# Streaming encoder layer on one core: key turns of the differential heads moved from TensorE to VectorE and to transfers of 128-byte runs

## The chip, the cores and the metric

One core of one Trainium2 chip runs the whole program. The metric is the device time in microseconds (us); before the change it is 2366.03 us, the median of 3 runs (2365.64 to 2366.45).

## The reference, cut to what matters

One layer is computed for 320 tokens: 256 of a new prompt and 64 (the sample) of a stream that already has 512 cached tokens. All is fp32.

```
x += 0.5 * SwiGLU(RMSNorm(x))              # 2048 -> 5632 -> 2048
z  = RMSNorm(x) @ w_in                     # 8 column groups, among them q, k, v of 8 differential heads
k_all = concat(cache_k, k_new)             # sample: 512 cached + 64 new tokens; prompt: its own 256
p1, p2 = softmax(q1.k1 - bias), softmax(q2.k2 - bias)    # a head of 128 is two halves of 64
out_A = RMSNorm((p1 - lam * p2) @ v_all)
out_B = multi-head latent attention
x += concat(out_A, out_B) @ w_out
x += 0.5 * SwiGLU(RMSNorm(x)); y = RMSNorm(x)
outputs: y, and the new k, v and latents as [token, head, 128]
```

## The kernel before, in words

Activations lie transposed in SBUF: 128 features on the partitions, 320 tokens along the row. A weight matrix is handled in units of 1 MB (512 rows by 512 columns). SyncE (SP) loads a unit into one of four slots of `raw`; ScalarE (ACT) rounds it into `w_hi` (line 605), VectorE (DVE) writes the rest `w_lo = raw - w_hi` (line 1047), and TensorE (PE) runs 16 tiles of three matmuls each (lines 1617 to 1619). The load of unit n waits until `w_lo` of unit n - 4 is written (`load`, line 418). `w_hi` and `w_lo` have two slots each. So all engines walk through the same list of units, and each engine's program is a list in fixed order: an instruction that waits holds up all behind it on its engine.

The projection `z` has eight groups z0 to z7 of four units (units Z+0 to Z+31). z0, z1, z2 are q, k, v of heads 0 to 3 (half 0), z3, z4, z5 those of heads 4 to 7 (half 1). The work on heads is set between the units by hand, the same in both halves:

- After the first unit of z2 (or z5) PE turns the new keys from `D_KT` (feature by token) with 12 transposes against the identity (`turn_tokens`, line 1826) into three PSUM banks; ACT copies them to `D_KTOK` (`drain_job`, line 829), and GpSimd (POOL) stores them with three DMAs (line 550).
- After the second unit PE turns the cached keys, loaded token by feature into `D_CST` by one POOL DMA of 1 MB (line 567), with 16 transposes (`turn_cache`, line 1837); ACT copies them to `D_CKT`. POOL then clears `D_QD` (line 574), ACT fills it with the sample's queries (line 862).
- After the third unit PE computes the scores of the first head (`da_scores`, lines 1847 to 1853). After the fourth, PE runs the remaining scores, turns the values (line 1826 again; ACT copies them to `D_VTOK`), transposes probabilities (lines 1877 to 1881) and multiplies by the values (lines 1892 to 1897). The tiles of unit Z+12 are cut into this stretch in half 0. The softmax runs on DVE (lines 1355 to 1419) and ACT (line 836).

`D_CST` is also the room of the values before they are turned, and `D_QD` lies in it. The load of the cached keys waits until `mov_lo` is complete (`mov_lo_done`, written at line 1064) in half 0, and for `n_out` in half 1.

Of the kernel before, what the change touches and what calls it, by code (L numbers as in the profile page):

```python
# [29 lines left out]
P = 128  # L30
D = 2048
KT = D // P
SEQ = 256
DEC = 64
# [5 lines left out]
UC = 512  # L40
# [11 lines left out]
LAM_INIT = 0.2  # L52


JOB_CC, JOB_CTOK, JOB_KV = 20, 23, 26
DA_SCALE = HALF ** -0.5
MLA_SCALE = QKH ** -0.5
NEG = -1e30
# [50 lines left out]
F_GS, F_H, F_SQ, F_ACC, F_V, F_T = 6144, 7424, 8704, 9984, 11264, 11584  # L109
D_QT, D_KT, D_VTOK, D_CKT, D_CV, D_P, D_AT, D_P3, D_CST, D_O0 = (  # L110
    0, 1280, 2560, 4096, 6144, 8192, 11008, 12032, 12160, 14208)
D_VT, D_KTOK, D_O1, D_QD = D_CST, D_P, D_P, D_CST + 1280
M_QN, M_QR, M_KN, M_WUV, M_VM, M_KR, M_P, M_AT = 0, 2560, 3840, 5120, 7168, 10752, 11584, 12992
M_CQ, M_CKV, M_KRAW, M_SQ, M_V, M_Y, M_T, M_CTOK = 0, 3840, 4480, 4800, 6080, 6400, 6720, 11584
M_QABS, M_QRD = 14400, 14976
# [20 lines left out]
def build(nc, x_prompt, x_sample, cache_k, cache_v, cache_ckv, cache_kr,  # L136
# [6 lines left out]
    with ctx:  # L143
# [79 lines left out]
        job_ready = sem("job_ready")  # L223
        job_drained = sem("job_drained")

        qd_zero = sem("qd_zero")
        qd_set = sem("qd_set")
        scores_ready = sem("scores_ready")
# [116 lines left out]
        def job_bank(n):  # L345

            if n < JOB_CC:

                hf, m = n // 10, n % 10
                return scores_half(hf) + m % 4 if m < 7 else 4 * hf + (2, 3, 2)[m - 7]  # L350
            if n < JOB_CTOK:
                return (1, 4, 5)[n - JOB_CC]
            if n < JOB_KV:
                return n - JOB_CTOK
            hb, j = (n - JOB_KV) // JOB_HB, (n - JOB_KV) % JOB_HB
            return (4, 5, 6, 7, 3)[j] if j < J_K[2] else turned_half(HEADS + 2 * hb) + (0, 1, 2, 0)[j - J_K[2]]
# [44 lines left out]
        def block_of(w, r0, c0, width=UC):  # L401

            return w[0, bass.ds(r0, UK * P), bass.ds(c0, width)].rearrange("(k p) c -> p k c", p=P)


        block = ctx.enter_context(nc.Block())

        @block.sync
        def _(sp):
# [43 lines left out]
            def z_loads(z):  # L453
                for q in range(4):
# [8 lines left out]
                    else:  # L463
                        load(n, 0, block_of(w_in, UC * q, Z_COLS[z], Z_WIDTH[z]), Z_WIDTH[z])

            for z in range(8):
                z_loads(z)

            def out_load(n, rows, cols):

# [41 lines left out]
                sp.wait_ge(y_odd if n % 2 else y_even, n // 2 + 1)  # L512
                sp.dma_start(y_rows(n), y_tokens(n)).then_inc(y_stored, 16)
            sp.wait_ge(y_stored, 16 * 12)
            sp.wait_ge(k_stored, 16 * 6)
            sp.wait_ge(v_stored, 16 * 6)
            sp.wait_ge(ctok_stored, 16 * 6)

# [2 lines left out]
        def _(pool):  # L521
# [27 lines left out]
                           else dst_sample[:, col:col + width])  # L549
                    pool.dma_start(dst, wk(at[t], width, slice(0, rows))).then_inc(stored, 16)  # L550

            kp = k_prompt[0, 0].rearrange("s h d -> s (h d)")
            ks = k_sample[0, 0].rearrange("s h d -> s (h d)")
            vp = v_prompt[0, 0].rearrange("s h d -> s (h d)")
            vs = v_sample[0, 0].rearrange("s h d -> s (h d)")
            ck = cache_k[0, 0].rearrange("s h d -> s (h d)").rearrange("(k p) c -> p k c", p=P)
            cv = cache_v[0, 0].rearrange("s h d -> s (h d)").rearrange("(k p) c -> p k c", p=P)

            def mix_traffic():
                for hf in range(2):  # L560
                    cols = slice(UC * hf, UC * hf + UC)

                    if hf == 0:
                        pool.wait_ge(mov_lo_done, 4)
                    else:
                        pool.wait_ge(n_out, 1)
                    pool.dma_start(wk3(D_CST, 4, UC), ck[:, :, cols]).then_inc(ck_in, 16)
                    pool.dma_start(wk3(D_CV, 4, UC), cv[:, :, cols]).then_inc(cv_in, 16)

                    pool.wait_ge(job_drained, 10 * hf + 3)  # L570
                    store_tokens([D_KTOK + UC * t for t in range(3)], UC, UC * hf, kp, ks, k_stored)

                    pool.wait_ge(job_drained, 10 * hf + 7)
                    pool.memset(wk(D_QD, UC), 0.0).then_inc(qd_zero, 1)
                    pool.wait_ge(job_drained, 10 * hf + 10)
                    store_tokens([D_VTOK + UC * t for t in range(3)], UC, UC * hf, vp, vs, v_stored)

                pool.wait_ge(o_copied, 8)
                pool.dma_start(wk3(M_CCKV, 4, KVL),
                             cache_ckv[0, 0].rearrange("(k p) c -> p k c", p=P)).then_inc(cc_in, 16)  # L580
                kr_src = cache_kr[0, 0].rearrange("(k p) c -> p k c", p=P)
                for half in range(2):
                    pool.dma_start(wk3(M_CKR, 4, P)[:, :, ROPE * half:ROPE * half + ROPE],
                                 kr_src).then_inc(cc_in, 16)
# [12 lines left out]
        def _(act):  # L597
# [249 lines left out]

            def job_steps(hf, j):

                if j == 1:  # L850
                    for t, (r0, rows) in enumerate(TOK):
                        n = 10 * hf + t
                        drain_job(n, wk(D_KTOK + UC * t, UC, slice(0, rows)), ps[0:rows, job_bank(n), :])
                if j == 2:
                    for hh in range(HB):
                        n = 10 * hf + 3 + hh
                        drain_job(n, wk(D_CKT + PAST * hh, PAST), ps[:, job_bank(n), :])
                    act.wait_ge(qd_zero, hf + 1)
                    act.wait_ge(drained, GR_Z + 3 * hf + 1)
                    for half in range(2):  # L860
                        d = slice(HALF * half, HALF * half + HALF)
                        last = act.copy(wk3(D_QD, 4, P, d)[:, :, DEC * half:DEC * half + DEC],
                                        wk3(D_QT, 4, T, d)[:, :, SEQ:T])
                    last.then_inc(qd_set, 1)
                if j == 3:
                    da_exps(HB * hf)

            for hf in range(2):
                for z in range(3 * hf, 3 * hf + 3):
                    z_steps(z)  # L870
                if hf == 1:

                    act.wait_ge(v_stored, 16 * 3)
                for t, (r0, rows) in enumerate(TOK):
                    n = 10 * hf + 7 + t
                    drain_job(n, wk(D_VTOK + UC * t, UC), ps[:, job_bank(n), :])

                def da_copy(h):
# [155 lines left out]
        def _(dve):  # L1034
# [268 lines left out]
            def z_steps(z, before=None):  # L1303


                for j in range(4):
                    if z % 3 or j:
                        next_lo(U_Z + 4 * z + j)
                    if z == 0 and j == 1:
                        moving_lo(1, 3, G_MIX)  # L1310
                    if z == 0 and j == 2:
                        norm_mean(1, 4 * ((GR_Z + 1) % 2))
                    if z == 0 and j == 3:
                        norm_rest(1)
                    if z in (3, 6):
                        da_norm(z // 3 - 1, j)
                    if z in (4, 7):
                        da_norm(z // 3 - 1, 4 + j)
                        if j == 1:

                            dve.wait_ge(n_out, z // 3)
                            z_drain(z - 1, before)
                    if z in (2, 5) and j == 3:

                        bias_and_max(HB * (z // 3))
                    if z == 7:
                        latent_steps(j)

            def inverse_sums(c):

# [13 lines left out]
            def bias_and_max(h):  # L1344
# [2 lines left out]
                p, b = p_at(h), scores_half(h // HB)  # L1347
                dve.wait_ge(scores_ready, h + 1)

                dve.wait_ge(k_stored, 16 * 3 * (h // HB + 1))  # L1350
                if h >= 2:

                    dve.wait_ge(at_ready, h - 2 if h % HB == HB - 1 else h - 1)
# [260 lines left out]
        def _(pe):  # L1614
# [198 lines left out]
            for hf in range(2):  # L1813
# [3 lines left out]

                def turn_tokens(n0, at):

                    for t, (r0, rows) in enumerate(TOK):  # L1820
                        if n0 % 10 and t == 2:

                            pe.wait_ge(job_drained, n0 + 1)
                        rows = P if n0 % 10 else rows
                        for hh in range(HB):
                            ins = pe.transpose(ps[0:rows, job_bank(n0 + t), P * hh:P * hh + P],  # L1826
                                               wk(at + T * hh + r0, rows), ident)
                        ins.then_inc(job_ready, 1)

                def turn_cache(hh):  # L1830

                    n = 10 * hf + 3 + hh
                    if hh:

                        pe.wait_ge(job_drained, n - 3)
                    for kt in range(4):
                        ins = pe.transpose(ps[:, job_bank(n), P * kt:P * kt + P], wk(D_CST + UC * kt + P * hh, P), ident)
                    ins.then_inc(job_ready, 1)

                def da_scores(h):  # L1840

# [14 lines left out]


                z_unit(3 * hf + 2, 0)

                pe.wait_ge(drained, GR_Z + 3 * hf + 2)  # L1860
                turn_tokens(10 * hf, D_KT)
                z_unit(3 * hf + 2, 1)
                pe.wait_ge(ck_in, 16 * (hf + 1))
                for hh in range(HB):
                    turn_cache(hh)
                z_unit(3 * hf + 2, 2)
                pe.wait_ge(job_drained, 10 * hf + 7)
                pe.wait_ge(qd_set, hf + 1)
                da_scores(HB * hf)
                z_unit(3 * hf + 2, 3)  # L1870
# [12 lines left out]
                def da_values(h):  # L1883
                    pe.wait_ge(at_copied, h + 1)
                    if h == HB * hf:
                        pe.wait_ge(job_drained, 10 * hf + 10)
                        pe.wait_ge(cv_in, 16 * (hf + 1))
                    if h >= 2:
                        pe.wait_ge(o_copied, h - 1)
# [11 lines left out]
                da_scores(h0 + 1)  # L1901

                pe.wait_ge(drained, GR_Z + 3 * hf + 3)
                turn_tokens(10 * hf + 7, D_VT)
                da_transpose(h0)
                z_tile(3 * hf + 3, 0, 0, 2)
                da_scores(h0 + 2)
# [330 lines left out]
```

## Time and profile before

| | us |
|---|---|
| median of the runs | 2366.03 |
| the profiled execution: its span from the first to the last instruction | 2363.3 |
| PE busy | 2354.1 |
| DVE busy | 1187.3 |
| ACT busy | 808.9 |
| POOL busy | 123.2 |

The profiled execution has no time of its own beside its span; what the runs' median has more, 2.7 us, lies before the first and after the last instruction. PE is busy nearly the whole span at the full granted clock (mean 0.999). The 16 DMA engines are busy for 44.0% of the span with SP's queue, which carries the weights. The heads of half 0 fall at 1000 to 1061 us, those of half 1 at 1112 to 1173 us.

### The profile page before, as it was taken

The numbers are of one execution on the slowest core, as the hardware profiler recorded it, in microseconds if no ns is written. First come the engines' busy times: TensorE is split into PE (matmuls) and PEld (weight loads), VectorE is DVE, ScalarE is ACT, GpSimd is POOL, SyncE is SP. The second block draws the span as 40 slices with busy tenths as digits, with TensorE's granted clock in tenths as the row PEclk, the third lists the DMA queues.
The fourth block names the chain that finished last, engine by engine and source line by source line (L and its number), as shares of the span: only waits on it lengthen the run. The fifth ranks groups of instructions, "written<-read, shape, count | busy, mean of one in ns | idle before, by whom it ended". The sixth has DMA issues, their size and how long they took to land.

```text
span 2363.3 us, 36472 instructions
## 1 busy us (share of the span) xinstructions
PE 2354.1 (100%) x16063; PEld 2332.3 (99%) x16063; DVE 1187.3 (50%) x945; ACT 808.9 (34%) x719; POOL 123.2 (5%) x64
## 2 busy tenths in 40 slices
PE   9999999999999999999999999999999999999998
PEld 9999999999999999999999899999999999999998
DVE  5444444444444445666695456434444444444445
ACT  6223232232332324353543444323232232232324
POOL 1000000000000000100100001000000000000000
PEclk9999999999999999999999999999999999999999
DMA  7444444444444444535345134444444444444442
GB/s 257 143 153 149 143 159 142 149 153 143 158 143 148 153 142 149 189 111 179 102 140 164 53 130 157 147 147 156 142 155 146 145 157 142 152 149 143 158 142 81
DMA packets 194617, 347.01 MB, mean 147 GB/s; under 512 B 10810, under 2 KB 35904, under 8 KB 194560
## 3 DMA queue, kind: packets, MB, share of 16 engines
q1 hardware_dynamic: 190864, 337.34, 44.0%
q0 software_dynamic: 2480, 7.63, 1.0%
q10 hardware_dynamic: 1216, 1.20, 0.2%
q8 instruction: 45, 0.74, 0.1%
q14 instruction: 12, 0.10, 0.0%
HBM read 340.50 MB, written 5.65 MB: 146 GB/s over the span
## 4 chain that ended last, share of the span: by engine, by line
PE 99%; DVE 1%; issue 0%; ACT 0%; POOL 0%; DVEq 0%; ACTq 0%; POOLq 0%
PE ps L1617 31%; PE ps L1618 31%; PE ps L1619 31%; PE ps L2009 0%; PE ps L2029 0%; PE ps L1997 0%; PE ps L2169 0%; PE ps L1732 0%; PE ps L1853 0%; PE ps L1847 0%; PE ps L1826 0%; PE ps L1736 0%; PE ps L2010 0%; PE ps L1793 0%; PE ps L1895 0%; DVE work L1356 0%
## 5 line engine op out<-in xcount | busy, mean ns | idle before, releaser
L1617 PE MATMUL ps<-mov_hi,w_hi 128*128 128x320 f32 x3568 | 1107.1, 310 | 0.4 <-DVE w_lo L1255 0.4
L1619 PE MATMUL ps<-mov_hi,w_lo 128*128 128x320 f32 x3568 | 1102.5, 309 | 0.0
L1618 PE MATMUL ps<-mov_lo,w_hi 128*128 128x320 f32 x3568 | 1102.5, 309 | 0.0
L1047 DVE TENSOR_TENSOR w_lo<-raw,w_hi 128x2048 fp32r<-128x2048 f32 x309 | 708.2, 2292 | 740.6 <-ACT w_hi L605 740.0
L605 ACT CAST w_hi<-raw 128x2048 fp32r<-128x2048 f32 x309 | 588.4, 1904 | 1417.7 <-PE ps L1619 1417.6
L1617 PEld LDWEIGHTS ps<-mov_hi,w_hi 128*128 128x128 f32 x3568 | 669.8, 188 | 1.9 <-issue 0.7
L1618 PEld LDWEIGHTS ps<-mov_lo,w_hi 128*128 128x128 f32 x3568 | 669.8, 188 | 0.6
L1619 PEld LDWEIGHTS ps<-mov_hi,w_lo 128*128 128x128 f32 x3568 | 669.7, 188 | 0.0
L1617 PE MATMUL ps<-h_hi,w_hi 128*128 128x320 f32 x1472 | 454.7, 309 | 0.0
L1619 PE MATMUL ps<-h_hi,w_lo 128*128 128x320 f32 x1472 | 454.4, 309 | 0.0
L1618 PE MATMUL ps<-h_lo,w_hi 128*128 128x320 f32 x1472 | 454.4, 309 | 0.0
L1617 PEld LDWEIGHTS ps<-h_hi,w_hi 128*128 128x128 f32 x1472 | 276.3, 188 | 0.0
L1618 PEld LDWEIGHTS ps<-h_lo,w_hi 128*128 128x128 f32 x1472 | 276.3, 188 | 0.0
L1619 PEld LDWEIGHTS ps<-h_hi,w_lo 128*128 128x128 f32 x1472 | 276.3, 188 | 0.0
L1114 DVE SCALAR_TENSOR_TENSOR xT<-ps,xT 128x1280 f32<-128x1280 f32 x87 | 129.8, 1491 | 233.9 <-PE ps L1619 233.8
L543 POOL TENSOR_TENSOR work<-work,rstd 128x1280 f32<-128x1280 f32 x22 | 84.0, 3820 | 1610.7 <-ACT work L641 1610.7
L1094 DVE TENSOR_TENSOR work<-ps,rstd 128x1280 f32<-128x1280 f32 x22 | 32.8, 1492 | 57.7 <-PE ps L1619 57.7
L1103 DVE TENSOR_TENSOR work<-ps,work 128x320 f32<-128x320 f32 x88 | 41.0, 487 | 30.4 <-PE ps L1619 30.4
L537 POOL TENSOR_TENSOR work<-work 128x1280 f32<-128x1280 f32 x6 | 20.6, 3441 | 320.0 <-ACT work L629 320.0
L1064 DVE SCALAR_TENSOR_TENSOR mov_lo<-xT,gains,mov_hi 128x320 fp32r<-128x320 f32 x32 | 31.8, 1052 | 0.0
L1108 DVE TENSOR_TENSOR h_lo<-work,h_hi 128x1280 fp32r<-128x1280 f32 x20 | 29.7, 1485 | 0.0
L829 ACT COPY work<-ps 128x512 f32<-128x512 f32 (+4 forms) x44 | 21.6, 540 | 21.0 <-PE ps L1619 9.0
(257 smaller groups left out, 767.0 us busy)
## 6 DMA issues: line engine op xcount, KB each, us to landing
raw<-in_ffn_w_up SPq DMA_DIRECT2D x88, 1024.0 KB, 5.1
raw<-in_ffn_w_down SPq DMA_DIRECT2D x88, 1024.0 KB, 5.0
raw<-in_ffn_w_gate SPq DMA_DIRECT2D x87, 1024.0 KB, 5.2
raw<-in_w_in SPq DMA_DIRECT2D x28, 1024.0 KB, 5.3
raw<-in_w_out SPq DMA_DIRECT2D x16, 1024.0 KB, 5.1
raw<-in_mla_w_uq SPq DMA_DIRECT2D x12, 256.0 KB, 4.2
raw<-in_w_in SPq DMA_DIRECT2D x4, 640.0 KB, 4.1
work<-in_x_prompt SPq DMA_DIRECT2D x8, 256.0 KB, 8.0
```

The source lines that it names most:

```text
L543: pool.tensor_tensor(wk3(F_GS, 4, T), wk3(F_GS, 4, T), R4, ALU.mult).then_inc(gate_scaled, 1)
L605: act.copy(w_hi[:, n % SPLIT_SLOTS, :], raw[:, n % RAW_SLOTS, :]).then_inc(hi_done, 1)
L829: act.copy(dst, src).then_inc(job_drained, 1)
L1047: dve.tensor_tensor(w_lo[:, n % SPLIT_SLOTS, :], raw[:, n % RAW_SLOTS, :], w_hi[:, n % SPLIT_SLOTS, :].bitcast(F32), ALU.subtract).then_in ...
L1064: last = dve.scalar_tensor_tensor(mov_lo[:, j, :], xT[:, j, :], gains[:, col + j:col + j + 1], mov_hi[:, j, :].bitcast(F32), ALU.mult, ALU ...
L1094: dve.tensor_tensor(wk3(F_GS, 4, T), bank4(g), R4, ALU.mult).then_inc(drained, 1)
L1103: dve.tensor_tensor(wk(F_H + T * k, T), bank4(g0 + 1)[:, k, :], wk(F_GS + T * k, T), ALU.mult).then_inc(h_tile if k < 3 else drained, 1)
L1108: dve.tensor_tensor(h_lo[:, 0:4 * T], wk(F_H, 4 * T), h_hi[:, 0:4 * T].bitcast(F32), ALU.subtract).then_inc(h_lo_done, 1)
L1114: dve.scalar_tensor_tensor(xT[:, 4 * q:4 * q + 4, :], bank4(g), 0.5, xT[:, 4 * q:4 * q + 4, :], ALU.mult, ALU.add).then_inc(drained, 1)
L1617: pe.matmul(out, w[0], x[0], start=first, stop=False)
L1618: pe.matmul(out, w[0], x[1], start=False, stop=False)
L1619: return pe.matmul(out, w[1], x[0], start=False, stop=last)
```

## The change

PE no longer turns keys. DVE turns blocks of 32 by 32 in place of it, and DMAs put the blocks where they belong, in runs of 32 floats (128 bytes). The values are still turned by PE.

- Cached keys: SP, not POOL, loads them. `cache_load` issues 16 DMAs in each half (4 heads by 4 blocks of 32 features). Each fills 32 partitions with 16 runs of 128 bytes, 512 runs in all. In half 0 SP issues them after the loads of z0 and a wait for `mov_lo_done` 4; in half 1 after the loads of z3 and a wait for the last probability transpose of half 0 (`at_ready` 4). One DVE transpose of 128x2048 in the second step of z2 and z5 makes `D_CKT` of it, then DVE (no longer POOL) clears `D_QD`. PE waits for `ckt_ready` before the first scores.
- New keys: one DVE transpose of 128x1280 in the first step of z2 and z5, from `D_KT` to `D_KTOK`, which now lies where `D_VTOK` is. POOL stores it with 24 DMAs in each half: 16 of 256 runs (prompt) and 8 of 128 runs (sample). ACT must wait for all of them before it copies the values to `D_VTOK`; DVE's wait for the key stores in `bias_and_max` goes.

```
@@ kernel, SP
+            def cache_load(hf):
+                for h in range(HB):
+                    for fb in range(4):
+                        sp.dma_start(squares(D_CST, PAST // SQ, fb, h),
+                                     square_rows(cache_k, hf, fb, h)).then_inc(ck_in, 16)
             for z in range(8):
                 z_loads(z)
+                if z == 0:
+                    sp.wait_ge(mov_lo_done, 4)
+                    cache_load(0)
+                if z == 3:
+                    sp.wait_ge(at_ready, HB)
+                    sp.wait_ge(job_drained, 3)
+                    cache_load(1)
@@ POOL
-                    pool.dma_start(wk3(D_CST, 4, UC), ck[:, :, cols]).then_inc(ck_in, 16)
                     pool.dma_start(wk3(D_CV, 4, UC), cv[:, :, cols]).then_inc(cv_in, 16)
-                    pool.wait_ge(job_drained, 10 * hf + 3)
-                    store_tokens([D_KTOK + UC * t for t in range(3)], UC, UC * hf, kp, ks, k_stored)
-                    pool.wait_ge(job_drained, 10 * hf + 7)
-                    pool.memset(wk(D_QD, UC), 0.0).then_inc(qd_zero, 1)
+                    pool.wait_ge(ktok_ready, hf + 1)
+                    for fb in range(4):
+                        for h in range(HB):
+                            pool.dma_start(square_rows(k_prompt, hf, fb, h), squares(D_KTOK, ...)).then_inc(k_stored, 16)
+                        for b in range(DEC // SQ):
+                            pool.dma_start(k_sample[...], part[...]).then_inc(k_stored, 16)
@@ ACT
-                (the copies of the turned new keys and of the turned cached keys)
+                act.wait_ge(k_stored, 16 * 24 * (hf + 1))
                 for t, (r0, rows) in enumerate(TOK):
                     drain_job(3 * hf + t, wk(D_VTOK + UC * t, UC), ps[:, job_bank(n), :])
@@ DVE
+            def turn_cache(hf):
+                dve.wait_ge(ck_in, 16 * 16 * (hf + 1))
+                dve.transpose(wk(D_CKT, HB * PAST), wk(D_CST, HB * PAST)).then_inc(ckt_ready, 1)
+                dve.wait_ge(ckt_ready, hf + 1)
+                dve.memset(wk(D_QD, UC), 0.0).then_inc(qd_zero, 1)
+            def turn_keys(hf):
+                dve.wait_ge(drained, GR_Z + 3 * hf + 2)
+                ...
+                dve.transpose(wk(D_KTOK, HB * T), wk(D_KT, HB * T)).then_inc(ktok_ready, 1)
@@ PE
                 z_unit(3 * hf + 2, 0)
+                z_unit(3 * hf + 2, 1)
+                z_unit(3 * hf + 2, 2)
                 pe.wait_ge(drained, GR_Z + 3 * hf + 2)
-                turn_tokens(10 * hf, D_KT)
-                z_unit(3 * hf + 2, 1)
-                pe.wait_ge(ck_in, 16 * (hf + 1))
-                for hh in range(HB):
-                    turn_cache(hh)
-                z_unit(3 * hf + 2, 2)
-                pe.wait_ge(job_drained, 10 * hf + 7)
+                pe.wait_ge(ckt_ready, hf + 1)
                 pe.wait_ge(qd_set, hf + 1)
                 da_scores(HB * hf)
```

## Rows read from the trace of the kernel before

**Rows 1.** The page, chain that ended last: shares of the span by engine.

```profile
PE 99%; DVE 1%; issue 0%; ACT 0%; POOL 0%; DVEq 0%; ACTq 0%; POOLq 0%
```

**Rows 2.** Waits of PE: line, releaser, us in total, times, longest.

```profile
PE ps L1826 <- ACT work L829: 0.5, 2, 0.3
```

**Rows 3.** Timeline of DVE, 955 to 1075.

```profile
957.28 1.93 DVE L1064 SCALAR_TENSOR_TENSOR mov_lo<-xT,gains,mov_hi 128x320 fp32r<-128x320 f32 x4
...
967.15 2.29 DVE L1047 TENSOR_TENSOR w_lo<-raw,w_hi 128x2048 fp32r<-128x2048 f32 x1 [0.97 <-ACT w_hi L605]
...
1003.47 2.29 DVE L1047 TENSOR_TENSOR w_lo<-raw,w_hi 128x2048 fp32r<-128x2048 f32 x1 [0.16 <-ACT w_hi L605]
1010.43 2.29 DVE L1047 TENSOR_TENSOR w_lo<-raw,w_hi 128x2048 fp32r<-128x2048 f32 x1 [4.67 <-ACT w_hi L605]
1018.77 2.29 DVE L1047 TENSOR_TENSOR w_lo<-raw,w_hi 128x2048 fp32r<-128x2048 f32 x1 [6.05 <-ACT w_hi L605]
```

**Rows 4.** Timeline of ACT, 955 to 1075, and of 1075 to 1200 (last).

```profile
965.20 1.91 ACT L605 CAST w_hi<-raw 128x2048 fp32r<-128x2048 f32 x1 [5.13 <-PE ps L1619]
...
972.78 1.91 ACT L605 CAST w_hi<-raw 128x2048 fp32r<-128x2048 f32 x1 [3.89 <-PE ps L1619]
...
1021.31 0.82 ACT L862 COPY work<-work 64x256 f32<-64x256 f32 x2 [0.62 <-POOL work L574]
...
1037.16 1.08 ACT L829 COPY work<-ps 128x512 f32<-128x512 f32 x2 [1.33 <-PE ps L1826]
...
1077.56 1.90 ACT L605 CAST w_hi<-raw 128x2048 fp32r<-128x2048 f32 x1 [4.29 <-PE ps L1619]
```

**Rows 5.** The chain in order of time: start us, us, what.

```profile
1008.40 1.31 PE ps L1826 x12
1016.75 1.75 PE ps L1837 x16
1025.54 0.86 PE ps L1847 x2
...
1119.70 1.31 PE ps L1826 x12
1128.05 1.75 PE ps L1837 x16
```

**Rows 6.** Timeline of POOL, 940 to 1190.

```profile
960.35 0.77 POOL L568 DMA_DIRECT2D work<-in_cache_da_v  x1
1012.13 1.65 POOL L550 DMA_DIRECT2D out<-work  x3 [51.01 <-ACT work L829]
1020.75 0.53 POOL L574 MEMSET work<- 128x512 f32 x1 [6.97 <-ACT work L829]
...
1174.39 1.50 POOL L583 DMA_DIRECT2D work<-in_cache_mla_krope  x2
```

**Rows 7.** Groups of DVE by form: busy us, mean ns.

```profile
L1378 DVE RECIPROCAL work<-work 128x640 f32<-128x640 f32 x4 | 16.6, 4145 | 0.0
```

**Rows 8.** Timeline of SP, 940 to 1075: start us, us from first to last, what.

```profile
942.44 49.56 SPq L418 DMA_DIRECT2D raw<-in_w_in  x8
998.67 22.79 SPq L460 DMA_DIRECT2D raw<-in_w_in  x4
1029.88 44.68 SPq L418 DMA_DIRECT2D raw<-in_w_in  x4
```

**Rows 9.** SP's queue, 1217.7 to 1225 (256-byte runs): packets, MB, share of 16 engines.

```profile
q1 hardware_dynamic: 4160, 1.05, 67.9%
```

**Rows 10.** SP's queue, 1021 to 1029 (512-byte runs).

```profile
q1 hardware_dynamic: 2076, 1.05, 49.2%
```

**Rows 11.** Line 495, SP: ns min/median/max of an issue, first and last start.

```profile
L495 SPq DMA_DIRECT2D raw<-in_mla_w_uq x12: 368/508/1284, 1217.7 to 1232.8; - x12
```

**Rows 12.** The page, DMA issues: KB each, median us to landing.

```profile
raw<-in_w_in SPq DMA_DIRECT2D x28, 1024.0 KB, 5.3
```

**Rows 13.** PE at its start, and line 1749: ns min/median/max, first and last start.

```profile
1.00 4.88 PE L1736 MATMUL ps<-ones 128*128 128x128 f32 x24 [1.00 <-POOL ones L522]
...
L1749 PE MATMUL ps<-ones x12: 275/275/275, 7.3 to 8.6; 128*128 128x128 f32 x12
```

**Rows 14.** Timeline of PE, 1052 to 1072: the last probability transpose of half 0.

```profile
1057.71 0.27 PE L1881 MATMUL ps<-tab,work 128*128 128x128 f32 x1
```

**Rows 15.** Line 550: us to landing, min/median/max.

```profile
DMA to landing us min/median/max: 2.4/3.0/6.9
```

More of the change, by code:

```diff
@@ L52 @@
 LAM_INIT = 0.2
-JOB_CC, JOB_CTOK, JOB_KV = 20, 23, 26
+JOB_CC, JOB_CTOK, JOB_KV = 6, 9, 12
 DA_SCALE = HALF ** -0.5
@@ L111 @@
     0, 1280, 2560, 4096, 6144, 8192, 11008, 12032, 12160, 14208)
-D_VT, D_KTOK, D_O1, D_QD = D_CST, D_P, D_P, D_CST + 1280
+D_VT, D_KTOK, D_O1, D_QD = D_CST, D_VTOK, D_P, D_CST + 1280
+SQ = 32
 M_QN, M_QR, M_KN, M_WUV, M_VM, M_KR, M_P, M_AT = 0, 2560, 3840, 5120, 7168, 10752, 11584, 12992
@@ L224, in build @@
         job_drained = sem("job_drained")
+        ckt_ready = sem("ckt_ready")
+        ktok_ready = sem("ktok_ready")
         qd_zero = sem("qd_zero")
@@ L347, in job_bank @@
             if n < JOB_CC:
-                hf, m = n // 10, n % 10
-                return scores_half(hf) + m % 4 if m < 7 else 4 * hf + (2, 3, 2)[m - 7]
+                hf, t = n // 3, n % 3
+                return 4 * hf + (2, 3, 2)[t]
             if n < JOB_CTOK:
@@ L403, in block_of, with squares, square_rows @@
             return w[0, bass.ds(r0, UK * P), bass.ds(c0, width)].rearrange("(k p) c -> p k c", p=P)
+        def squares(at, n, fb, h):
+            part = wk(at, HB * SQ * n, slice(SQ * fb, SQ * fb + SQ))
+            return part.rearrange("p (h b j) -> p h b j", h=HB, j=SQ)[:, h, :, :]
+        def square_rows(dram, hf, fb, h):
+            return dram[0, 0].rearrange("(b i) h d -> i h b d", i=SQ)[:, HB * hf + h, :, SQ * fb:SQ * fb + SQ]
         block = ctx.enter_context(nc.Block())
@@ L514, in _ @@
             sp.wait_ge(y_stored, 16 * 12)
-            sp.wait_ge(k_stored, 16 * 6)
+            sp.wait_ge(k_stored, 16 * 48)
             sp.wait_ge(v_stored, 16 * 6)
@@ L550, in store_tokens @@
                     pool.dma_start(dst, wk(at[t], width, slice(0, rows))).then_inc(stored, 16)
-            kp = k_prompt[0, 0].rearrange("s h d -> s (h d)")
-            ks = k_sample[0, 0].rearrange("s h d -> s (h d)")
             vp = v_prompt[0, 0].rearrange("s h d -> s (h d)")
             vs = v_sample[0, 0].rearrange("s h d -> s (h d)")
-            ck = cache_k[0, 0].rearrange("s h d -> s (h d)").rearrange("(k p) c -> p k c", p=P)
             cv = cache_v[0, 0].rearrange("s h d -> s (h d)").rearrange("(k p) c -> p k c", p=P)
@@ L566, in mix_traffic @@
                         pool.wait_ge(n_out, 1)
-                    pool.dma_start(wk3(D_CST, 4, UC), ck[:, :, cols]).then_inc(ck_in, 16)
                     pool.dma_start(wk3(D_CV, 4, UC), cv[:, :, cols]).then_inc(cv_in, 16)
-                    pool.wait_ge(job_drained, 10 * hf + 3)
-                    store_tokens([D_KTOK + UC * t for t in range(3)], UC, UC * hf, kp, ks, k_stored)
-                    pool.wait_ge(job_drained, 10 * hf + 7)
-                    pool.memset(wk(D_QD, UC), 0.0).then_inc(qd_zero, 1)
-                    pool.wait_ge(job_drained, 10 * hf + 10)
+                    pool.wait_ge(ktok_ready, hf + 1)
+                    for fb in range(4):
+                        for h in range(HB):
+                            pool.dma_start(square_rows(k_prompt, hf, fb, h),
+                                           squares(D_KTOK, T // SQ, fb, h)[:, 0:SEQ // SQ, :]).then_inc(k_stored, 16)
+                        for b in range(DEC // SQ):
+                            part = wk(D_KTOK, HB * T, slice(SQ * fb, SQ * fb + SQ)).rearrange("p (h c) -> p h c", h=HB)
+                            pool.dma_start(k_sample[0, 0, SQ * b:SQ * b + SQ, HB * hf:HB * hf + HB, SQ * fb:SQ * fb + SQ],
+                                           part[:, :, SEQ + SQ * b:SEQ + SQ * b + SQ]).then_inc(k_stored, 16)
+                    pool.wait_ge(job_drained, 3 * hf + 3)
                     store_tokens([D_VTOK + UC * t for t in range(3)], UC, UC * hf, vp, vs, v_stored)
@@ L848, in job_steps @@
             def job_steps(hf, j):
[L850 to L853, printed above, removed]
                 if j == 2:
-                    for hh in range(HB):
-                        n = 10 * hf + 3 + hh
-                        drain_job(n, wk(D_CKT + PAST * hh, PAST), ps[:, job_bank(n), :])
                     act.wait_ge(qd_zero, hf + 1)
@@ L873, in _ @@
                     act.wait_ge(v_stored, 16 * 3)
+                act.wait_ge(k_stored, 16 * 24 * (hf + 1))
                 for t, (r0, rows) in enumerate(TOK):
-                    n = 10 * hf + 7 + t
+                    n = 3 * hf + t
                     drain_job(n, wk(D_VTOK + UC * t, UC), ps[:, job_bank(n), :])
@@ L1322, in z_steps @@
                             z_drain(z - 1, before)
+                    if z in (2, 5) and j == 0:
+                        turn_keys(z // 3)
+                    if z in (2, 5) and j == 1:
+                        turn_cache(z // 3)
                     if z in (2, 5) and j == 3:
@@ L1327, in z_steps @@
                         latent_steps(j)
+            def turn_cache(hf):
[5 more added lines that the diff above has]
+                dve.wait_ge(drained, GR_Z + 3 * hf + 2)
+                if hf == 1:
+                    dve.wait_ge(v_stored, 16 * 3)
+                dve.transpose(wk(D_KTOK, HB * T), wk(D_KT, HB * T)).then_inc(ktok_ready, 1)
             def inverse_sums(c):
@@ L1348, in bias_and_max @@
                 dve.wait_ge(scores_ready, h + 1)
-                dve.wait_ge(k_stored, 16 * 3 * (h // HB + 1))
                 if h >= 2:
@@ L1818, in turn_tokens @@
                 def turn_tokens(n0, at):
-                    for t, (r0, rows) in enumerate(TOK):
-                        if n0 % 10 and t == 2:
+                    for t, (r0, _) in enumerate(TOK):
+                        if t == 2:
                             pe.wait_ge(job_drained, n0 + 1)
-                        rows = P if n0 % 10 else rows
                         for hh in range(HB):
-                            ins = pe.transpose(ps[0:rows, job_bank(n0 + t), P * hh:P * hh + P],
-                                               wk(at + T * hh + r0, rows), ident)
+                            ins = pe.transpose(ps[:, job_bank(n0 + t), P * hh:P * hh + P],
+                                               wk(at + T * hh + r0, P), ident)
                         ins.then_inc(job_ready, 1)
[L1830 to L1838, printed above, removed]
                 def da_scores(h):
@@ L1858, in _ @@
                 z_unit(3 * hf + 2, 0)
+                z_unit(3 * hf + 2, 1)
+                z_unit(3 * hf + 2, 2)
                 pe.wait_ge(drained, GR_Z + 3 * hf + 2)
-                turn_tokens(10 * hf, D_KT)
-                z_unit(3 * hf + 2, 1)
-                pe.wait_ge(ck_in, 16 * (hf + 1))
-                for hh in range(HB):
-                    turn_cache(hh)
-                z_unit(3 * hf + 2, 2)
-                pe.wait_ge(job_drained, 10 * hf + 7)
+                pe.wait_ge(ckt_ready, hf + 1)
                 pe.wait_ge(qd_set, hf + 1)
@@ L1885, in da_values @@
                     if h == HB * hf:
-                        pe.wait_ge(job_drained, 10 * hf + 10)
+                        pe.wait_ge(job_drained, 3 * hf + 3)
                         pe.wait_ge(cv_in, 16 * (hf + 1))
@@ L1903, in _ @@
                 pe.wait_ge(drained, GR_Z + 3 * hf + 3)
-                turn_tokens(10 * hf + 7, D_VT)
+                turn_tokens(3 * hf, D_VT)
                 da_transpose(h0)
```

## The prediction

> **What bounds the kernel now.** The first view to read is the chain that ended last: PE holds 99% of it [rows 1]. The list of PE's waits then shows that it hardly ever waits, 0.5 us in all at the turned values [rows 2]. So the span is the sum of what PE issues: every PE instruction taken away is worth its own time, and every wait put in front of PE is paid in full, as there is no other slack. Which waits are near is read from the timelines of SP, DVE and ACT: a unit reaches PE by load, w_hi (1.91 us) and w_lo (2.29 us) [rows 3, 4], and each engine is early by a certain amount, the cover.
>
> **What the change removes.** Per half PE loses 12 transposes of new keys, 1.31 us, and 16 of cached keys, 1.75 us [rows 5]. That is 3.06 us a half, 6.1 us over both. ACT's copies of them and POOL's clearing of D_QD (0.53 us, [rows 6]) lie beside PE's work and are worth nothing.
>
> **DVE's turns.** For a DVE transpose the trace has no row. Its cost per element lies between 1.12 ns (w_lo, 2048 elements in 2.29 us, [rows 3]) and 6.5 ns (the reciprocal, 640 in 4.145 us, [rows 7]); nothing excludes an even cheaper one, which would gain nothing since it is hidden. I take the lower end, as a copy-like move is nearest to the subtraction: 1.4 us for 1280 elements, 2.3 for 2048. turn_keys runs after w_lo of 1003.47 to 1005.76 and is done at 1007.2; the next w_lo starts at 1010.43. turn_cache starts at 1012.7 less the 1.3 us that PE is ahead by then at most, and ends with its 0.6 us of clearing near 1015.6; the w_hi that the following w_lo waits for ends 1.9 us after PE leaves the second unit, about 1017.3. ACT then needs 0.82 us for D_QD [rows 4], and PE wants scores at 1025.54 - 3.06 = 1022.5 [rows 5]. So both turns and the new wait for ckt_ready cost nothing at this price. At 6.5 ns they last 8.3 and 13.3 us, the scores start near 1031, and each half loses 8 to 10 us.
>
> **The cached keys' load, half 0.** This is the step with a price. SP now stands still after z0's loads until mov_lo_done 4, at 957.28 + 1.93 = 959.2 [rows 3], then issues 16 DMAs of 512 runs, and only then the load of unit Z+4, which so far went out at 942.44 [rows 8]. Four loads that before went out from 942.44 on are queued behind it. Unit Z+4 is wanted by ACT at 965.20 [rows 4], and by PE at 972.75: the w_hi of 972.78 was released when PE left unit Z+3 [rows 4]. So a landing up to 968.5 would cost PE nothing (4.2 us for w_hi and w_lo).
> How long do 8192 runs of 128 bytes take? A run of 256 bytes took 0.679 x 7.3 x 16 / 4160 = 19.1 ns of an engine [rows 9], a run of 512 bytes 0.492 x 8 x 16 / 2076 = 30.3 ns [rows 10]. Halving once more along that line gives 19.1 - 5.6 = 13.5 ns; I set this as the low end, and 30.3 ns, no cheaper than a run four times as long, as the high end. I take 18 ns, near to the 256-byte row, since a fixed part per run must show more the shorter it is and the source now steps by 4 KB. That is 8192 x 18 / 16 = 9.2 us. SP's own issuing, 16 x 0.508 = 8.1 us [rows 11], runs beside it. POOL's load of the cached values, 1 MB, still goes out at the same moment (960.35, [rows 6]) and shares the engines: 2.6 us more, from 1 MB at some 400 GB/s, half of a load's 5.3 us [rows 12]. The other 2.7 us of these 5.3 I split, as an estimate, into 1.1 from the issue to the first byte and 1.6 from the last byte to the semaphore.
> Sum: 959.2 + 1.1 + 9.2 + 2.6 = 972.1; the unit's own 2.6 + 1.6 gives 976.3 landed; w_hi and w_lo 4.2: PE can start at 980.5 in place of 972.75. Stall 7.7 us. With 13.5 ns it is 5.4, with 30.3 ns 14.0. Units Z+5 to Z+7 follow each 2.6 us later while PE takes 7.0 for a unit (the step from 1003.47 to 1010.43, [rows 3]), so there is one stall and not four. Behind ACT's waiting w_hi stand the root of the norm, and behind DVE's w_lo its reciprocal and the drain of z0; they are as late as PE is, and their cover stays, but for some 0.2 us at unit Z+5.
> The Trainium skill ("DMA: Bandwidth & Descriptors", "Why small descriptors are slow (HBM only)") counts a fixed three cycles per packet beside one for every 32 bytes. By it, as an estimate, a 128-byte run would take 7/11 of a 256-byte one, 12 ns, and the stall would be some 3 us shorter, the time 2366. The 256 and 512 byte rows (19.1 and 30.3, a ratio of 0.63) are close to its 11/19. The same page's specifications name 512 bytes as the least for full rate, which speaks against the change; the rows agree in that 512 bytes at 30.3 ns are 17 GB/s an engine and 256 bytes 13.
>
> **PE after a stall.** No row shows PE idle for microseconds inside the kernel. The nearest is its start: 24 matmuls of 128 columns in 4.88 us, 203 ns each, where the same form at 7.3 to 8.6 us came every 118 ns [rows 13]. If a stall of 8 us brings that back, 24 x 85 ns = 2.0 us are lost; if not, nothing. I take 2.0, as the idle time is long against the 0.15 us of each of a unit's 48 matmuls.
> The Trainium skill ("TensorE: Matmul & The Clock Gate", "Rules for kernel authors") says that idle gaps between bursts bring the lower clock (1.2 GHz) back. By it the loss is the same term of about 2 us; without it the sum is 2 us less. The granted clock before is 0.999 throughout, so nothing here tests it.
>
> **The cached keys' load, half 1.** SP stands until the last probability transpose of half 0, 1058.0 [rows 14]. Then 1.1 + 9.2 us, and no load of values beside it: 1068.3, the next weight unit (Z+16) lands at 1072.5. ACT wants it at 1077.56 [rows 4]. Cover 5.1 us, so nothing; at 30.3 ns 15.5 us and 1078.8 landed: 1.2 us of stall. The issue of Z+16 moves from 1029.88 [rows 8] to there, and Z+17 to Z+19 come in turn behind it in time.
>
> **The new keys' stores.** POOL issues 24 DMAs where it had three. An issue cost 0.55 us for 128 runs (1.65 / 3) and 0.75 for 512 [rows 6]; 16 x 0.6 + 8 x 0.55 = 14.0 us, from 1007.2 to 1021.2, last landing 3.0 to 6.9 us later [rows 15], at most 1028.1. ACT's copy of the values waits for it, at 1037.16 - 3.06 = 1034.1 [rows 4]. 6 us of cover, so nothing. The data, 5120 runs at 30.3 ns over 16 engines, are 9.7 us and lie inside. The gone wait of DVE for key stores was met long before 1029, and is worth nothing.
>
> **The sum.** -6.1 + 7.7 + 0.2 + 2.0 = +3.8 us on the span of 2363.3, so 2367.1; with the 2.7 us that the median has outside the span, 2369.8. From no change, 2366.03, a measurement here can tell about 0.2%, 4.7 us: 2361.3 to 2370.8.
>
> **Rivals.**
> - Cheap transfers (faster). The 16 DMAs and the unit behind them overlap better: 13.5 ns or less per run, little harm by the values' load, no slow start. The stall must be under 1.4 us for a gain of 0.2%; at none the time is 2366.0 - 6.1 = 2359.9. For it: DMA engines are idle over half the time. Against it: Z+4 goes out 25 us later, at 967.3 even if only SP's issuing counts (959.2 + 8.1), and its cover was 20.8 (landed at 947.7, needed at 968.5 for PE's start at 972.75). Chance 0.13.
> - Dear runs (slower). 30 ns or more per run: 14.0 + 1.2 + 0.2 + 2.0 - 6.1 = +11.3, 2377; at 50 ns, 25.6 us a half, 24 and 11 us: about 2398. For it: 4 KB steps in the source, no row of 128 bytes. Chance 0.22.
> - The other new waits (slower). POOL's stores hold up ACT's copies of the values, or DVE's turns the scores. It decides when a store costs over 1.0 us (24 of them fill 1007.2 to 1034.1 less landing), or a turned element over some 3 ns. At 1.2 us a store both halves lose near 5, 2379. For it: many small stores; against it the rows of 0.55 to 0.75 us. Chance 0.15.
> - My forecast, one stall of 5 to 9 us at Z+4 that eats the saving: 2364 to 2373, chance 0.50.
>
> **Range and chances.** 2361 to 2384 takes in the forecast, most of the dear runs and of the other waits, and leaves out the full gain and the far ends. Of the forecast's 0.50 some 0.08 lies over 2370.8: faster 0.13, same 0.42, slower 0.45.
>
> **What would show it.** Right: PE idle once, for 5 to 9 us at 973, released by w_lo of unit Z+4, with its load issued at 967 to 970; no PE wait at line 1847 nor on line 829 beyond the old ones; PE matmuls of line 1617 slower just after the stall. Wrong: a stall at 1084, or in both halves near 1022 or 1034; a DVE transpose over 5 us; no stall at all.

## The result and the profile after

The changed kernel takes 2369.17 us (median; 2367.90 to 2370.41, 21 runs), the kernel before 2366.01 us (2365.45 to 2366.60, 21 runs). The ratio is 1.0013, 95% interval 1.0008 to 1.0019: some 3 us slower. The forecast was 2369.8 us, range 2361 to 2384. The profiled execution has a span of 2367.9 us, 4.6 more than before, though PE is busy 2.6 us less (2351.5 for 2354.1). What a run has outside its span is 2.3 us in the kernel before and 1.8 in the changed one (medians of their runs), so a difference of medians is 0.5 us under the difference of spans; that the changed kernel's profiled execution, 2369.69 us, lies 0.5 over its median makes up 0.5 more.

PE's waits of the changed kernel (line, releaser, us in total, times, longest) have one new row beside that of [rows 2]:

```profile
PE ps L1656 <- issue: 7.1, 1, 7.1
...
PE ps L1864 <- ACT work L856: 0.6, 2, 0.3
```

Where it lies, and what stands before it, is in the chain and in the timelines of SP, ACT and DVE of the changed kernel (start us, us, what). The chain first; "issue" stands for a time in which the profile shows nothing that PE waited for; what it waited for is read from the times of the other engines:

```profile
973.37 7.09 issue
980.46 0.60 PE ps L1656
981.07 0.27 PE ps L1657
981.33 0.27 PE ps L1658
981.60 0.27 PE ps L1656
```

SP, to be held beside [rows 8]:

```profile
934.94 0.37 SPq L430 DMA_DIRECT2D raw<-in_w_in  x1
959.91 10.66 SPq L482 DMA_DIRECT2D work<-in_cache_da_k  x16
970.61 32.00 SPq L430 DMA_DIRECT2D raw<-in_w_in  x8
1009.29 21.49 SPq L472 DMA_DIRECT2D raw<-in_w_in  x4
1065.62 8.30 SPq L482 DMA_DIRECT2D work<-in_cache_da_k  x16
```

ACT and DVE, beside [rows 3, 4]:

```profile
976.14 1.90 ACT L632 CAST w_hi<-raw 128x2048 fp32r<-128x2048 f32 x1 [15.39 <-DMA raw<-in_w_in]
```

```profile
978.07 2.29 DVE L1069 TENSOR_TENSOR w_lo<-raw,w_hi 128x2048 fp32r<-128x2048 f32 x1 [11.21 <-ACT w_hi L632]
```

Read from the bottom up: w_lo of unit Z+4 ends at 980.36 and PE starts at 980.46; w_hi started at 976.14, when the unit's DMA landed; SP issued that DMA at 970.61, after 16 DMAs that took it 10.66 us. Before, it went out at 942.44 [rows 8]. From issue to landing the unit took 5.5 us, hardly more than the usual 5.3 [rows 12]: it was late because it was issued late, and the short runs ahead of it held it up no further.

Then the time goes on being lost. PE's matmuls stand 0.267 us apart behind the wait, where 0.147 is their pace. The windows of the changed kernel (stretch, its length, busy and count of PE, PEld, DVE, ACT, POOL, then PE's granted clock, DMA share, GB/s):

```profile
973.37:980.46 7.09, 0.00 (x0) 0.03 (x1) 2.39 (x2) 4.29 (x4) 0.00 (x0) 0.68 1.05 394
980.46:986.30 5.84, 5.84 (x22) 5.84 (x23) 5.67 (x9) 1.15 (x1) 0.00 (x0) 0.51 1.02 372
```

The granted clock was 0.51 for 5.84 us, the lower of its two levels (1.2 GHz). 22 matmuls took 5.84 us; at 0.147 they take 3.2: 2.6 us lost. In half 1 no wait beyond the old ones and no such stretch shows (granted clock 1.00).

### The profile page after: what moved, and what is told of

It is laid out like the page before. It is cut to its first block, busy times and chain, and to the rows that moved or that the text cites. A ratio compares the mean times of both kernels' runs of the same rounds, so it can differ in the third digit from the quotient of the medians.

```text
span 2367.9 us, 36424 instructions
## 1 busy us (share of the span) xinstructions
PE 2351.5 (99%) x16007; PEld 2329.4 (98%) x16007; DVE 1195.7 (50%) x951; ACT 802.3 (34%) x705; POOL 144.8 (6%) x102
## 4 chain that ended last, share of the span: by engine, by line
PE 98%; DVE 1%; issue 0%; ACT 0%; POOL 0%; ACTq 0%; DVEq 0%; POOLq 0%
PE ps L1656 31%; PE ps L1657 31%; PE ps L1658 31%; PE ps L2032 0%; PE ps L2052 0%; PE ps L1775 0%; PE ps L2020 0%; PE ps L2192 0%; PE ps L1881 0%; PE ps L1875 0%; PE ps L1771 0%; PE ps L2033 0%; PE ps L1832 0%; PE ps L1918 0%; DVE work L1395 0%
## 5 line engine op out<-in xcount | busy, mean ns | idle before, releaser
L1528 DVE TENSOR_TENSOR xT<-ps,xT 128x1280 f32<-128x1280 f32 x11 | 16.4, 1489 | 23.1 <-PE ps L1658 23.1
```

## The experiments

All kernels start from the changed one, the last two from it with the loads after z1 already in place. The medians (7 to 11 runs of each, 21 of the changed one; 25 and 28 of the kernel before beside them), the span of the profiled execution and PE's wait, in us:

| | median | lowest to highest | span | PE's wait at Z+4 |
|---|---|---|---|---|
| before | 2365.84 and 2366.07 | 2365.12 to 2366.76 | 2363.3 | none |
| changed | 2369.17 | 2367.90 to 2370.41 | 2367.9 | 7.1 |
| loads after z1 | 2358.78 | 2358.46 to 2360.09 | 2357.4 | none |
| one head early | 2360.53 | 2359.77 to 2363.61 | 2358.6 | 0.8 |
| two heads early | 2365.86 | 2364.55 to 2366.70 | 2362.7 | 3.8 |
| long runs | 2360.88 | 2360.35 to 2361.69 | 2358.6 | 1.5 |
| values late | 2366.47 | 2366.00 to 2367.38 | 2364.5 | 5.2 |
| load from POOL | 2359.14 | 2358.62 to 2359.57 | 2357.5 | none |
| stores late | 2363.89 | 2362.18 to 2366.26 | 2364.3 | none |
| turns twice | 2359.26 | 2358.85 to 2359.64 | 2357.1 | none |

**Loads after z1.**

```
             for z in range(8):
                 z_loads(z)
-                if z == 0:
+                if z == 1:
                     sp.wait_ge(mov_lo_done, 4)
                     cache_load(0)
```

> The 16 loads of cached keys of half 0 go out after the weight loads of z1, not of z0; all else as in the changed kernel. My theory (one stall of PE at unit Z+4, 7.1 us, and the slower matmuls behind it, because SP issued the unit's load only at 970.6): both go, and what is left is the removed PE work of 6.1 us: span near 2357.2, median near 2360, 9 us under the changed kernel and 6 under the one before. The load of unit Z+8 goes out some 4 us later than before and has over 15 us of cover. Rival A (the cost is the load of 128-byte runs itself, wherever it stands: it takes the DMA engines from the weights): a stall of similar length shows at a later unit, and the median stays over 2364. Rival B (part of the 3.1 us is spent on the new stores, waits or DVE turns): no stall in one place, but the median near 2363.

Measured 2358.78 us, ratio 0.9971 to before (0.9959 to 0.9982). PE's waits are those of before:

```profile
PE ps L1775 <- POOL ones L549: 1.0, 1, 1.0
PE ps L1864 <- ACT work L856: 0.6, 2, 0.3
PE ps L1656 <- DVE w_lo L1277: 0.4, 1, 0.4
```

SP's timeline shows the 16 loads one group later, and even slower to issue (12.51 us); POOL's load of the values and the last weight loads of z1 run beside them:

```profile
957.72 5.40 SPq L430 DMA_DIRECT2D raw<-in_w_in  x2
963.17 12.51 SPq L482 DMA_DIRECT2D work<-in_cache_da_k  x16
975.73 9.06 SPq L430 DMA_DIRECT2D raw<-in_w_in  x3
```

So the same 16 loads cost nothing there; rival A falls. The span is 5.9 us under the one of before, against 6.1 of removed PE work; the stores, the new waits and the DVE turns cost some 0.2 us together by this, and rival B falls. Of the 10.5 us between this span and that of the changed kernel, 7.1 are the wait and 2.6 the slow matmuls; the other 0.8 is not accounted for, some 0.35 of it stands ahead of the wait (the sums of the norm at 965.44 here, at 965.79 there). This version is faster than both kernels.

**One head early, two heads early.**

`cache_load(hf, a, b)` here loads heads a to b - 1 only.

```
                 if z == 0:
                     sp.wait_ge(mov_lo_done, 4)
-                    cache_load(0)
+                    cache_load(0, 0, 1)          # two heads: (0, 0, 2)
+                if z == 1:
+                    cache_load(0, 1, 4)          # two heads: (0, 2, 4)
```

> Of the 16 loads of half 0 only the 4 of the first head go out after z0's weight loads, the other 12 after z1's. My theory: SP issues unit Z+4 at about 962.5 (4 x 0.67 us after 959.9); it lands near 970, PE waits about 1.3 us, and its matmuls stay at the rate of 0.147 us: median near 2361.2. Rival (any wait of PE there brings the slow matmuls, which cost 2.6 us in the changed kernel): near 2364.

> Of the 16 loads of half 0 the 8 of two heads go out after z0's weight loads, the other 8 after z1's. My theory: SP issues unit Z+4 near 965.2, PE waits near 4 us; without slow matmuls the median is near 2363.9, with the whole loss of 2.6 us near 2366.5. Which of the two comes tells whether the slow stretch depends on the length of the wait. Rival (the wait doesn't follow SP's issue time but the DMA engines): the wait is the same 7 us as with all 16.

The load of unit Z+4 and its followers on SP, with one head and with two:

```profile
961.47 4.83 SPq L430 DMA_DIRECT2D raw<-in_w_in  x4
...
966.00 2.61 SPq L430 DMA_DIRECT2D raw<-in_w_in  x4
```

With one head PE waits 0.8 us and goes on at full pace; 2360.53, near the 2361.2 expected (nine of the ten runs lie within 2361.4, one took 2363.61, and no trace shows why). With two it waits 3.8 us, and the windows show the clock fall only after PE has started again:

```profile
972.52:976.30 3.78, 0.01 (x1) 0.01 (x1) 2.37 (x2) 3.75 (x4) 0.00 (x0) 1.00 1.05 397
976.30:977.70 1.40, 1.38 (x9) 1.40 (x10) 1.40 (x1) 1.17 (x1) 0.00 (x0) 0.94 1.06 391
977.70:981.00 3.30, 3.30 (x14) 3.30 (x13) 3.16 (x5) 0.00 (x0) 0.00 (x0) 0.51 1.04 237
981.00:984.00 3.00, 3.00 (x22) 3.00 (x22) 2.82 (x5) 0.00 (x0) 0.00 (x0) 1.00 0.52 80
```

Its span, 5.3 us over that of the loads after z1, is 3.8 of wait and 1.5 of slow matmuls. The median, 2365.86, is 7.1 over, between the two numbers expected (2363.9 and 2366.5). The profiled execution, 2364.55, is the fastest of the eleven, and a single trace doesn't show how long the wait, or the slow stretch, was in the others. Both runs say that the later SP issues unit Z+4, the longer PE waits, and that the wait of 0.8 us cost itself alone. The rival, the same 7 us of wait, falls.

**Long runs.** The scores of the sample against cached keys are of other numbers here.

```
-                for h in range(HB):
-                    for fb in range(4):
-                        sp.dma_start(squares(...), square_rows(cache_k, hf, fb, h)).then_inc(ck_in, 16)
+                sp.dma_start(wk3(D_CST, 4, UC), ck[:, :, UC * hf:UC * hf + UC]).then_inc(ck_in, 16)
@@ DVE, turn_cache
-                dve.wait_ge(ck_in, 16 * 16 * (hf + 1))
+                dve.wait_ge(ck_in, 16 * (hf + 1))
```

> The cached keys are loaded by SP at the same two places as in the changed kernel, but by one DMA of 1 MB in runs of 2 KB, not by 16 in runs of 128 bytes; so D_CST holds them in another layout and the scores of the sample against cached keys are of other numbers. My theory (the stall is the time SP needs to issue 16 DMAs, 10.7 us): SP issues unit Z+4 near 960.7, behind 2 MB of cache data; it lands near 970, PE waits 1 to 2 us, no slow matmuls: median 2361 to 2362. Rival (it is SP's wait for mov_lo, 17 us late, that costs, not the number or length of runs): the wait stays 5 us or more and the median at 2366 or over.

```profile
958.73 0.37 SPq L481 DMA_DIRECT2D work<-in_cache_da_k  x1
959.14 22.50 SPq L430 DMA_DIRECT2D raw<-in_w_in  x6
```

One issue of 0.37 us in place of 10.66, a wait of 1.5 us, no slow matmuls, 2360.88: as my theory had it, and the rival falls. So the 16 issues of short runs cost 5.6 of the 7.1 us. The 1.5 that stay are not the price of SP's late start alone: the unit went out at 959.14 and landed only at 969.39, 10.2 us later in place of the usual 5.3, with 1 MB of cached keys ahead of it and 1 MB of values beside it. Had it landed in 5.3 us, it would have been there at 964.4, before the 968.5 up to which a landing costs nothing. This run changes the number of DMAs and the length of their runs together, so it does not tell which of the two makes the issuing long. A row of before bears on it: 256 KB in 1024 runs took 0.508 us to issue [rows 11], 1 MB in long runs 0.37, which speaks for the number of DMAs; one DMA of 8192 short runs was not run.

**Values late.**

```
-                    pool.dma_start(wk3(D_CV, 4, UC), cv[:, :, cols]).then_inc(cv_in, 16)
+                    if hf == 1:
+                        pool.dma_start(wk3(D_CV, 4, UC), cv[:, :, cols]).then_inc(cv_in, 16)
                     pool.wait_ge(ktok_ready, hf + 1)
+                    if hf == 0:
+                        pool.dma_start(wk3(D_CV, 4, UC), cv[:, :, cols]).then_inc(cv_in, 16)
```

> The changed kernel, but POOL loads the cached values of half 0 only after the new keys are turned, so no second load shares the DMA engines with SP's 16. My theory (the 10.7 us of issuing are long because the queues are full; half 1, with nothing beside it, took 8.3 us): SP issues unit Z+4 near 968.3, PE waits about 4.7 us in place of 7.1, the slow matmuls stay in part: median near 2366.5. Rival (SP's own issuing of 16 DMAs takes 10.7 us whatever runs beside it): no change, 2369.2.

```profile
959.43 8.52 SPq L482 DMA_DIRECT2D work<-in_cache_da_k  x16
967.99 10.38 SPq L430 DMA_DIRECT2D raw<-in_w_in  x5
```

8.52 us of issuing in place of 10.66, a wait of 5.2, and 2366.47 us, the number expected; the rival (10.7 us whatever runs beside it) falls. SP is held up by what else is in the DMA engines: an issue took 0.53 us here (0.70 the longest), 0.67 beside the values (2.59 the longest), 0.78 beside the values and the weights of z1.

Side by side, the five runs in which PE waited at Z+4 (the landing is the moment at which ACT, which stood waiting for it, starts on the unit):

| | SP issues Z+4 | it lands | PE's wait | low clock behind it |
|---|---|---|---|---|
| long runs | 959.14 | 969.39 | 1.5 | no |
| one head early | 961.47 | 969.35 | 0.8 | no |
| two heads early | 966.00 | 972.00 | 3.8 | yes |
| values late | 967.99 | 973.75 | 5.2 | yes |
| changed | 970.61 | 976.14 | 7.1 | yes |

In the last three the landing follows the issue by 5.5 to 6.0 us, so the issue sets the wait. In the first two it takes 10.2 and 7.9 us, and there the data that share the engines set it. (PE was ready for the unit at 972.2 to 973.4, not at the same moment in each; so equal landings gave 1.5 and 0.8.)

**Load from POOL.**

```
-                if z == 0:
-                    sp.wait_ge(mov_lo_done, 4)
-                    cache_load(0)
@@ POOL, ahead of the load of the values, after mov_lo_done
+                    if hf == 0:
+                        for h in range(HB):
+                            for fb in range(4):
+                                pool.dma_start(squares(...), square_rows(cache_k, hf, fb, h)).then_inc(ckp_in, 16)
@@ DVE, turn_cache
-                dve.wait_ge(ck_in, 16 * 16 * (hf + 1))
+                dve.wait_ge(ck_in if hf else ckp_in, 16 * 16)
```

> The 16 loads of half 0 are issued by POOL, ahead of the cached values, at the same moment (mov_lo complete), and SP's queue holds only weights there, as in the kernel before. My theory (the stall is the place in SP's queue): unit Z+4 goes out near 942 again, no wait of PE, median 2359 to 2360. Rival (the 128-byte runs fill the DMA engines and starve the weights whoever issues them): PE waits for a unit between Z+5 and Z+8, median over 2362.

```profile
960.03 10.39 POOL L592 DMA_DIRECT2D work<-in_cache_da_k  x16 [4.70 <-DVE mov_lo L1089]
970.40 0.79 POOL L594 DMA_DIRECT2D work<-in_cache_da_v  x1
```

The same 16 transfers at the same moment, 10.39 us of issuing on POOL, unit Z+4 issued by SP at 942.96, and no wait of PE: 2359.14 us. The rival falls: the 7.1 us come from the place in SP's queue, not from the traffic of the short runs. One thing moved with the edit: the values' load now follows the 16 on POOL and starts 10 us later (970.40 for 960.18), so the two did not run together.

**Stores late.** From the kernel with the loads after z1:

```
                     pool.wait_ge(ktok_ready, hf + 1)
+                    pool.wait_ge(lo_done, U_Z + 12 * hf + 12)
```

> The kernel with the loads after z1, but POOL starts the 24 stores of new keys of each half only when w_lo of the third unit of z2 or z5 is written, near 1019.7 in place of 1006. 24 x 0.57 us of issuing end near 1033.4, the last lands 3 to 5 us later, near 1037 to 1038, and ACT may copy the values only then; without the wait it would at 1034. My theory of the bound (the stores have some 6 us of cover and cost PE past it one for one): 3 to 4 us of wait in each half, median 2365 to 2367. Rival (the stores have more cover, since issues and landings overlap better): the median stays under 2362.

The chain of this kernel goes through the last store in both halves:

```profile
1033.45 0.55 POOL out L601
1033.99 3.28 DMA out<-work
1037.29 0.59 ACT work L857
...
1147.13 0.54 POOL out L601
1147.67 1.72 DMA out<-work
1149.46 0.59 ACT work L857
```

PE waits 4.4 us in two places (3.0 and 1.4) where the kernel it starts from waits 0.6, and in half 0 the chain then has matmuls of 0.27 us again, at the lower clock:

```profile
1034.00:1042.00 8.00, 5.02 (x26) 4.78 (x26) 4.91 (x12) 2.87 (x7) 2.23 (x5) 0.68 0.14 46
```

In finer windows the granted clock is 1.00 until 1036.9, 0.50 from there, 1 us before the end of the wait, and 1.00 again from 1043.7. So the 3.0 us cost about as much again: the span is 6.9 us over, 3.8 of it waiting, and the other 3.1 are for the most part this slow stretch. Behind the 1.4 us of half 1 the clock stays at 1.00. The profiled execution, 2366.09 us, is the second slowest of the eleven (2362.18 to 2366.26); the median, 2363.89, is 5.1 over the kernel it starts from, and I had expected 6 to 8 over. It is outside my range, 2365 to 2367, and the rival's, under 2362. The copy of half 0 came when expected (1037.29; 1037 to 1038), while the cover of half 1 was larger than I had taken it, as the last store landed in 1.72 us. That stores past their cover cost PE is shown by the chain; that they do so one for one is not. (The step that the stores wait for is the w_lo of the fourth unit of z2, written while PE is at the third; POOL began at 1020.87.)

**Turns twice.** From the kernel with the loads after z1:

```
+                link(dve.transpose(wk(D_CKT, HB * PAST), wk(D_CST, HB * PAST)))
                 dve.transpose(wk(D_CKT, HB * PAST), wk(D_CST, HB * PAST)).then_inc(ckt_ready, 1)
@@ and the same for D_KTOK
```

> The kernel with the loads after z1, with each of DVE's four turns done twice, one after the other: 1.5 and 2.3 us more in each half. My theory (DVE's turns lie in its gaps of 3 to 6 us between two w_lo): nothing, median 2358.8 as without the doubling. Rival (they have little cover, and ACT's filling of D_QD or the next w_lo comes late): up to 2 us in each half, 2361 to 2363.

2359.26 us for 2358.78, span 2357.1 for 2357.4: nothing that can be told from no change. DVE's turns are hidden with room to double. The rival falls.

## Why the prediction was right, point by point

- **PE's saving, 6.1 us.** Shown: with the wait gone the span is 5.9 us under that of before (the medians 7.1, of which 0.5 lies outside the span; interval 4.3 to 9.7 by the ratio).
- **DVE's turns hidden.** Right, and the price too: 2.3 and 1.4 us were taken from the element rate of the subtraction, 2.31 and 1.50 measured. Groups of DVE in the changed kernel:

```profile
L1358 DVE STREAM_TRANSPOSE work<-work 128x2048 f32<-128x2048 f32 x2 | 4.6, 2305 | 0.0
L1367 DVE STREAM_TRANSPOSE work<-work 128x1280 f32<-128x1280 f32 x2 | 3.0, 1504 | 0.0
```

- **The stall at Z+4, forecast 7.7 us at 972.75, landed 976.3.** Measured 7.1 at 973.37, landed 976.1. The place, the length and the mechanism (the unit goes out late behind the 16 loads) are right; the terms that add up to the length are not, and that they came out so near was luck: two errors cancelled. A run of 128 bytes took not 18 but 13.7 ns of an engine, from SP's queue of the changed kernel between 1066 and 1076 (0.728 x 10 x 16 / 8481; 33 of the packets are weights), just above the low end of my range:

```profile
q1 hardware_dynamic: 8481, 1.12, 72.8%
```

  So the runs need 7 us, not 9.2, less than the 8.3 us that SP took to issue them in that half, and do not set the pace. What does is SP's issuing, which I took at 0.508 us each, 8.1 us, lying beside the transfers. Line 482 in the changed kernel, issue in ns (min/median/max):

```profile
L482 SPq DMA_DIRECT2D work<-in_cache_da_k x32: 328/488/2594, 959.9 to 1073.4; - x32
```

  The median is right and the tail is not: single issues take up to 2.6 us when the values' load runs beside them, and 0.70 at most without it (values late). I had added the values' 2.6 us as data ahead of the unit; they came as 2.1 us of longer issuing (8.52 to 10.66, values late). With the right price of a run, 13.5 ns, my sum gave a stall of 5.4 us, 1.7 short of what was measured. The 0.2 us added for unit Z+5 show in no wait.
- **The 2.7 us outside the span.** Carried over from one profiled execution of before; the runs have 2.3 there before and 1.8 in the changed kernel. So a third error is hidden in the nearness of 2369.8 to 2369.17: the forecast span, 2367.1, is 0.8 under the profiled one, and the time 0.6 over the median.
- **12 ns a run and 3 us less.** The Trainium skill ("DMA: Bandwidth & Descriptors", "Why small descriptors are slow (HBM only)"): the run's price, 13.7 ns, lies nearer to the 12 worked out from it as an estimate than to my 18. The time that I drew from it (2369.8 less 3.1 is 2366.7, not the 2366 written) still missed, as the price of a run didn't set the stall.
- **The slow matmuls, 2.0 us from PE's start.** Right in kind (granted clock 0.51 behind the wait), 2.6 in size. The Trainium skill ("TensorE: Matmul & The Clock Gate", "Why this matters for your kernels") has the rule that idle gaps bring the lower clock back; the traces agree for the waits of 3.0 (stores late), 3.8, 5.2 and 7.1 us and show no fall for 0.8, 1.4 and 1.5.
- **Half 1 free.** Right: SP was done at 1073.9, and ACT took unit Z+16 at 1085.17 when PE released it.
- **The stores free.** Right: 0.585 us an issue for 256 runs and 0.558 for 128 (0.6 and 0.55 taken), landing within 5.5 us. The stores-late run shows that starting them some 13 us later is too late.
- **The rivals.** Cheap transfers came nearly true in the price of a run (13.7 ns for 13.5) and in nothing else: the values' load did harm, 2.1 us of issuing, the slow matmuls came, and the stall hung on the queue. Dear runs are refuted. The other new waits don't exist at this placement.
- **The signs.** One sign was a little off: Z+4 was issued at 970.61, not at 967 to 970, and the profile names no releaser of PE; that it was w_lo follows from the times, 980.36 and 980.46.

## What to carry to other kernels

A DMA put into the queue that feeds the bounding engine costs first what it delays there: ask when the next load behind it was issued so far, and what its cover is. What it moves comes second, and counts when it shares the engines with that load (the 1.5 us of the long runs). Sixteen short-run DMAs held the queue for 8 to 12 us where one long one held it for 0.37; place such DMAs where the loads behind have the most cover, or on another engine's queue; here that alone turned 3 us of loss into 7 of gain. A wait of a saturated PE that lets its clock fall costs more than itself: 1.5 us more for a wait of 3.8, 2.6 for one of 7.1, and up to 3.1 for one of 3.0, so it needs a term of its own.

## What the runs showed of the hardware that was not expected

- An SP issue of 512 runs of 128 bytes took 0.52 to 0.53 us with no other load in the engines, 0.67 beside one other 1 MB load and 0.78 beside that and the weights; the issuing engine stands still for the difference. On POOL it took 0.65.
- With the wait of 3.8 us the granted clock stayed at 1.00 through the wait, and fell 1.2 us after PE had started again; with 7.1 us it fell inside the wait (mean 0.68 over it), and with 3.0 us (stores late) too. So the length of a wait alone didn't say when the clock fell.
